# A hybrid SSM and convolution decoder layer on 8 cores: half of the last tile's SSM input moved from the convolution into gate b, its LayerNorm placed later and closer, state outputs in six buffers

**Profiler page.** One profiled execution on the slowest core, in us unless ns is written; L12 is line 12 of the kernel. 1 busy time (PEld: TensorE's weight loads), 2 busy tenths in 40 slices (PEclk: granted clock), 3 DMA queues, 4 the chain that ended last, 5 costly groups with the idle time before them and its releaser, 6 DMA issues.

```text
span 1544.9 us, 30000 instructions; the slowest of 8 cores (1529.5 to 1544.9 us)
## 1 busy us (share of the span) xinstructions
PE 1277.3 (83%) x11094; PEld 699.9 (45%) x11094; DVE 901.1 (58%) x1662; ACT 475.6 (31%) x843; POOL 368.9 (24%) x583
## 2 busy tenths in 40 slices
PE   2667788877447987899759998988999999999994
PEld 1334644555234433455534553545445545544442
DVE  5677378657436769875105698877332342345776
ACT  2336533222223566156534100224103203202221
POOL 5323206786877820000000000000000000001343
PEclk8878999989778989899779999999999999999997
DMA  8744551588993311265683244002303103203112
GB/s 171 170 97 125 139 149 57 146 254 238 282 265 128 67 40 28 62 173 159 212 201 71 69 137 109 1 28 55 55 1 76 35 1 66 44 0 74 63 69 82
DMA packets 67195, 162.14 MB, mean 105 GB/s; under 512 B 15199, under 2 KB 40991, under 8 KB 58701
## 3 DMA queue, kind: packets, MB, share of 16 engines
q1 hardware_dynamic: 59277, 109.67, 23.7%
q0 software_dynamic: 5040, 36.93, 13.7%
q10 hardware_dynamic: 2736, 13.63, 2.7%
HBM read 159.86 MB, written 38.72 MB: 129 GB/s over the span
## 4 chain that ended last, share of the span: by engine, by line
PE 55%; DVE 18%; issue 8%; DMA 8%; POOL 5%; ACT 4%; DVEq 1%; SPq 0%; POOLq 0%; ACTq 0%
PE PS L1202 19%; PE PS L1220 16%; PE PS L1211 9%; PE PS L1400 4%; DMA WSL<-winsc 3%; PE PS L1234 1%; DMA W<-wall 1%; DMA nim_s<-OST 1%; POOL XH L1028 1%; DVE XH L1961 1%; DVE XH L1691 1%; POOL XH L1027 1%; DVE R L2197 1%; DVE PS L1958 1%; POOL SCR L1025 1%
## 5 line engine op out<-in xcount | busy, mean ns | idle before, releaser
L1220 PE MATMUL PS<-WSL,H 128*128 128x512 bf16 x1088 | 243.2, 381 | 9.5 <-DVE H L2155 9.5
L1019 POOL DMA_DIRECT2D WSL<-wall x26 | 14.5, 560 | 796.3 <-PE PS L1220 312.1
L1458 ACT ACTIVATE H<-PS,VECS 128x432 bf16<-128x432 f32 (+1 forms) x160 | 98.3, 622 | 311.7 <-PE PS L1202 311.7
L1211 PE MATMUL PS<-XB,WSL 128*128 128x440 bf16 (+1 forms) x800 | 160.9, 358 | 21.0 <-DMA W<-wall 9.3
L1220 PEld LDWEIGHTS PS<-WSL,H 128*128 128x128 bf16 x1088 | 106.4, 98 | 140.1 <-issue 13.9
L2229 DVE TENSOR_TENSOR R<-PS,R 128x512 f32<-128x512 f32 x136 | 94.0, 691 | 126.2 <-PE PS L1220 126.2
L2155 DVE TENSOR_TENSOR H<-H 128x432 bf16<-128x432 bf16 (+1 forms) x160 | 69.5, 444 | 128.1 <-ACT H L1458 127.4
L1202 PE MATMUL PS<-X,WSL 128*128 128x432 bf16 (+1 forms) x640 | 122.8, 353 | 5.6 <-DVE X L2211 5.6
L1211 PEld LDWEIGHTS PS<-XB,WSL 128*128 128x128 bf16 x800 | 77.7, 98 | 97.4 <-issue 31.0
L1202 PE MATMUL PS<-X,WS 128*128 128x432 bf16 (+1 forms) x640 | 119.6, 347 | 0.0
L1211 PE MATMUL PS<-XB,W 128*128 128x440 bf16 (+1 forms) x480 | 106.0, 375 | 10.4 <-DVE GL L1926 10.4
(11 more groups left out here) (217 smaller groups left out, 1997.7 us busy)
## 6 DMA issues: line engine op xcount, KB each, us to landing
WSL<-wall POOLq DMA_DIRECT2D x26, 1024.0 KB, 10.5
WSL<-winsc ACTq DMA_DIRECT2D x11, 1024.0 KB, 9.3
X<-gsc SPq DMA_DIRECT2D x32, 303.0 KB, 7.0
WA<-winsc SPq DMA_DIRECT2D x8, 1024.0 KB, 6.8
XS<-xp SPq DMA_DIRECT2D x15, 512.0 KB, 10.3
R<-xp SPq DMA_DIRECT2D x15, 512.0 KB, 5.2
yp<-R SPq DMA_DIRECT2D x15, 512.0 KB, 2.7
X<-gsc SPq DMA_DIRECT2D x32, 220.0 KB, 8.2
```

Source lines behind the costliest of these rows:

```text
L1211: ins = MM(shifts(b, t), lhsT=wm[:, kc, o4 * 128:(o4 + 1) * 128], rhs=x[:, kc], start=(kc == 0), stop=(kc == 7))
L1220: ins = MM(PS[:, b, :], lhsT=cols(act, 128 * r, 128)[:, kc, :], rhs=wm[:, kc, :], start=(kc == 0 and bias is None), stop=(kc == 7))
L1458: return ACT.activation(out=out, in_=in_, func=func, bias=bias, scale=scale)
```

**Timings so far.**

| | us |
|---|---|
| median of 3 runs | 1551.93 (1542.37 to 1685.6) |
| the profiled execution: time, span of its slowest core (core 3) | 1545.94, 1544.9 |
| spans of the eight cores | 1529.5 to 1544.9 |
| TensorE busy on core 3 | 1277.3 (83%) |
| VectorE, ScalarE, GpSimd busy | 901.1, 475.6, 368.9 |

**Task.**

```python
def trunk_layer(x, h0_re, h0_im, conv_buf, p):
    proj = x @ p['w_in'] + p['b_in']          # u | conv glu (2) | gate_a | gate_b
    y, h_re, h_im = s5_scan(u, h0_re, h0_im, ...)      # diagonal complex SSM, 64 groups x 64 states
    z = jax.nn.gelu(y)
    pa = (z * jax.nn.sigmoid(z @ p['w_glu'] + p['b_glu'])) @ p['w_a_out']
    glu = cg[..., :CONV_WIDTH] * jax.nn.sigmoid(cg[..., CONV_WIDTH:])
    cv = causal_depthwise_conv(hist, p['conv_w'], p['conv_b'])       # width 31
    cv = jax.nn.silu(layer_norm(cv, p['conv_ln_g'], p['conv_ln_b']))
    pb = cv @ p['w_b_out'] + p['b_b_out']
    mix = (gate_a * pa + gate_b * pb) @ p['w_o'] + p['b_o']
    x = layer_norm(ALPHA * x + mix, p['ln1_g'], p['ln1_b'])
    hdn = jnp.square(jax.nn.relu(x @ p['w_ff1'] + p['b_ff1']))
    x = layer_norm(ALPHA * x + hdn @ p['w_ff2'] + p['b_ff2'], p['ln2_g'], p['ln2_b'])
    return x, h_re, h_im, new_buf             # h_re, h_im (the last SSM states) are outputs too
```

**Modification.** In the tables: the quarters (4, 2) and (4, 3) move from behind C 36 and C 38 to behind GB 1 and GB 3, the last tile's second four run steps from C 39 and GB 0, 1, 2 to GB 5, 6, 7, 8. The LayerNorm starts six chunks later and its tiles stand nine chunks apart instead of eleven: the sums behind chunks 10, 19, 28, 37, 46; the last tile's normalisations start behind 48 instead of 50, the others' last two come one and two chunks after the sixth instead of four and five. `ssm_in("GB", k)` is called in the bank plan and on TensorE, ScalarE and VectorE, and SyncE has the same steps behind its C loop. ScalarE's first gate b evacuation waits for tile 3's inputs instead of tile 4's.

State outputs: OST's two places plus four in SCR (GpSimd's scratch, no longer used by then). Copy i waits for store i-6. As BC2 lies on SCR, its row load now waits for stores 4 to 9.

```diff
-SSM_IN |= {("C", 27): (4, 0), ("C", 29): (4, 1), ("C", 36): (4, 2), ("C", 38): (4, 3)}
+SSM_IN |= {("C", 27): (4, 0), ("C", 29): (4, 1), ("GB", 1): (4, 2), ("GB", 3): (4, 3)}
...
-RUN_STEP |= {("C", 39): (4, 1, 1), ("GB", 0): (4, 1, 2), ("GB", 1): (4, 1, 3), ("GB", 2): (4, 1, 4)}
+RUN_STEP |= {("GB", 4 + l): (4, 1, l) for l in range(1, 5)}
...
-LN_SQ = {i: (0, (2 * i, 2 * i + 1)) for i in range(4)}
-LN_SQ |= {11 * t + 6 + i: (t + 1, range(4 * i, 4 * i + 4)) for t in range(4) for i in range(2)}
-LN_ST = {11 * t + 4: t for t in range(NTI)}
-LN_SQRT = {11 * t + 5: t for t in range(NTI)}
-LN_RQ = {5: 0} | {11 * t + 5: t for t in range(1, NTI)}
-LN_NORM = {11 * t + n: (t, cs) for t in range(4) for n, cs in ((8, (0, 1)), (9, (2,)), (10, (3, 4)), (11, (5,)), (15, (6,)), (16, (7,)))}
-LN_NORM |= {50: (LAST, (0, 1)), 51: (LAST, (2, 3)), 52: (LAST, (4, 5)), 53: (LAST, (6,)), 54: (LAST, (7,))}
-LN_SILU = {11 * t + 17: (t, range(8)) for t in range(4)}
+LN_SQ = {6 + i: (0, (2 * i, 2 * i + 1)) for i in range(4)}
+LN_SQ |= {6 + 9 * t + 6 + i: (t + 1, range(4 * i, 4 * i + 4)) for t in range(4) for i in range(2)}
+LN_ST = {6 + 9 * t + 4: t for t in range(NTI)}
+LN_SQRT = {6 + 9 * t + 5: t for t in range(NTI)}
+LN_RQ = {6 + 9 * t + 5: t for t in range(NTI)}
+LN_NORM = {6 + 9 * t + n: (t, cs) for t in range(4) for n, cs in ((8, (0, 1)), (9, (2,)), (10, (3, 4)), (11, (5,)), (13, (6,)), (14, (7,)))}
+LN_NORM |= {6 + 42 + i: (LAST, cs) for i, cs in enumerate(((0, 1), (2, 3), (4, 5), (6,), (7,)))}
+LN_SILU = {6 + 9 * t + 15: (t, range(8)) for t in range(4)}
...
-    ost_out = [dma("ost_out0"), dma("ost_out1")]
+    ost_out = [dma(f"ost_out{i}") for i in range(6)]
...
+    def ost(i):
+        i = i % 6
+        return OST[:, i] if i < 2 else SCR[:, (i - 2) // 2, 128 * (i % 2):128 * (i % 2) + 128]
...
         after_ssm_in("C", 39)
+        for k in range(6):
+            after_ssm_in("GB", k)
...
-                row_load(BC2, 2, "ln1_g")
+                row_load(BC2, 2, "ln1_g", *(AT["ost", i] for i in range(4, 10)))
...
-                ACT.wait_ge(*P_SI.at(LAST, 7))
+                ACT.wait_ge(*P_SI.at(LAST - 1, 7))
...
-            if i >= 2:
-                DVE.wait_ge(*AT["ost", i - 2])
+            if i >= 6:
+                DVE.wait_ge(*AT["ost", i - 6])
```

More of the change, by code:

```diff
@@ L302, in bank_plan @@
             pre_c(kind.upper(), k)
+            ssm_in(kind.upper(), k)
     for k in range(64):
@@ L987, in sp_program @@
                 dst = (nre_s, nim_s)[ri][128 * g4:128 * (g4 + 1), :] if g4 < 4 else (nre_p, nim_p)[ri]
-                SP.dma_start(out=dst, in_=OST[0:ncol, i % 2, :]).then_inc(*ost_out[i % 2].inc())
-                AT["ost", i] = ost_out[i % 2].last()
+                SP.dma_start(out=dst, in_=ost(i)[0:ncol, :]).then_inc(*ost_out[i % 6].inc())
+                AT["ost", i] = ost_out[i % 6].last()
             if k == 48:
@@ L1369, in pe_program @@
             dense_xb(("gb", 0, k), wm, oc % 4, t).then_inc(*P_GB.inc(0, k))
+            ssm_in("GB", k)
             conv_stats(k)
@@ L2046, in state_out @@
             DVE.wait_ge(*P_SS.at(0, i))
-            if i >= 2:
-                DVE.wait_ge(*AT["ost", i - 2])
-            DVE.tensor_copy(out=OST[0:ncol, i % 2, :], in_=PS[0:ncol, b, 0:128]).then_inc(*D_SS.inc(0, i))
+            if i >= 6:
+                DVE.wait_ge(*AT["ost", i - 6])
+            DVE.tensor_copy(out=ost(i)[0:ncol, :], in_=PS[0:ncol, b, 0:128]).then_inc(*D_SS.inc(0, i))
         def gains(n, g, v, after):
```

**Predicted.** TensorE, busy 83% of the span, was taken as the bound. Span 1544.9 + 0.9 (GB and BO) - 6.5 (SO) = 1539.3, with the profiled time 1.0 above: 1540; forecast band 1535 to 1545, range 1520 to 1552.

**After the run.** The kernel needs nearly the same time, 0.39% less.

The changed kernel's median is 1541.47 us (10 executions, 1537.87 to 1672.16) against 1546.53 us for the kernel before on the same chip; the ratio is 0.9961, 95% interval 0.9944 to 0.9979. (Ratios here are over executions in which both halves of the chip had the same clock; medians are over all.) The profiled execution took 1540.15 us, its slowest core, core 6, 1539.1 us.

The account below looks back on a forecast made before the run.

Parts of the forecast that it names:

- Quarters, nothing either way: C to GB: moving the last two quarters costs and gains nothing; TensorE again idles 3.8 us for weights.
- The wait ahead of the first sums, 2.3 us and slow matmuls behind it: GB: TensorE waits 2.3 us instead of 3.8 for run steps, about 1.5 more for the half clock after a stop.
- Pace of nine, the steps between: GB: sums follow at 16.4 us, then after silu stops of 8.1 and 2.8; fourth sums end at 579.5, before 578.6.
- From here both kernels have the same work left: After the fourth sums: VectorE sets the time until BO 15, so GB and BO together stay at +0.9 us.
- The state outputs, -6.5: SO: waits for store i-2 go, group inputs then hold TensorE; SO ends at 798.1, -6.5 us, bounds -25 and 0.
- When groups 6 and 7 are issued, 762 and 766: SO: these inputs start at 762 and 766, lie in the casts' shadow, and land at 785.5 and 789.
- Behind SO, 0: WG onward: WG is bound by TensorE and starts when SO ends, so no further change.
- A: SO: the casts do not matter and SO gains nearly all of 25 us; total 1522; chance 0.15.
- the 25 us: SO: upper bound of the gain, from TensorE's idle time and lost clock between 748 and 792.
- B: GB: the pace pays, first silu stop stays 5.2, tail starts 4 to 6 earlier; total 1534; chance 0.15.
- C: SO: groups 6 and 7 land so late that the end stays at 804; total 1547; chance 0.1.
- D: GB and BO: ScalarE becomes GB's bound, later batches stop TensorE longer, +5.2, +5.2, +3; total 1553; chance 0.1.

Follow-up runs that it names:

- the late casts: Changed kernel with the cast of glu part 1, or of parts 0 and 1, held until group 7's input has landed: 0.9914 and 0.9928, or 0.9948.
- tables and quarters alone: Changed kernel with the state outputs back in two places; quarters, run steps and LayerNorm as changed: ratio 0.9996 to the kernel before.
- the 1.0041: Kernel before with the statistics every nine chunks instead of eleven, from the same start, other LN tables alike: ratio 1.0041 to the kernel before.
- six places alone: Kernel before with six places for the state outputs and BC2's wait for stores 4 to 9, nothing else changed: ratio 0.9957 to the kernel before.
- both casts late: Changed kernel with the casts of glu parts 0 and 1 both held until group 7's input has landed: ratio 0.9948 to the kernel before.

**Why the prediction was right, and where it was not.**

Forecast 1540, 0.4% less; measured 0.39% less. The larger terms held, four did not, and part of the fit is luck: the forecast's terms (+0.9, -6.5, 0) and the measured ones (-0.1, -7.2, +1.9) differ by -1.0, -0.7 and +1.9, which nearly cancel.

- **Quarters, nothing either way:** right. 3.55 us of idle for 3.8, and 267.1 against 267.7 with them back.
- **The wait ahead of the first sums, 2.3 us and slow matmuls behind it:** mis-sized. It is 1.29, and the sums ran in 3.14 us (508.43 to 511.57), one in 0.35, where the earlier trace rows have 6 and 0.53 at a granted clock of 0.52: behind this shorter stop the slow stretch did not come. From the quarter to the end of the sums it is 17.5 us, forecast 20.5.
- **Pace of nine, the steps between:** right to 0.2 us. Second sums' end 16.3 behind the first (16.4), third 26.8 (26.8), fourth 21.0 (21.0), with stops of 7.66 (8.1) and 2.83 (2.8).
- **"From here both kernels have the same work left":** mis-sized. From the last of the fourth sums to SO the changed kernel takes 156.0 us on the mean of cores (again: 155.9, 156.8), the kernel before 154.7. Before the fourth sums it had won 1.4; the sum, +0.9 forecast, is -0.1. The working took the rest as a constant. It is not: behind BO 16 the changed kernel takes 111.8 to 112.7 us in its three executions, the kernel before 109.5. Of these 2.3 to 3.2 us, 1.1 to 1.5 are a longer stop of TensorE behind VectorE's wait for `BBI<-cim`, in the kernel before 1.7 on the mean; the rest stays open.
- **The state outputs, -6.5:** -7.2 measured. Stops at groups 3, 5 and 6, the last 9.08 where near 10 was forecast; SO is 63.4 long on core 6, where the forecast's end of 798.1 is 63.6 behind the start of SO in the kernel before, 734.5. The casts' shadow is shown by the late casts. The rule that the forecast took from the Trainium skill (DMA: Bandwidth & Descriptors, section Queues, rings and completion order), one whole packet from each queue in turn, agrees with 102 against 100 packets here.
- **When groups 6 and 7 are issued, 762 and 766:** group 6 at 759.15, group 7 at 773.49, no earlier than in the earlier trace rows. SyncE itself was held up: starts that take 0.5 us took 3.44, 4.95 and 3.97 while the casts ran. The working had a start cost nothing once its wait was gone. It did no harm: group 7 landed at 787.1, just ahead of its first chunk at 787.30, and no core of the changed kernel stops for it.
- **Behind SO, 0:** mis-sized, +1.9 (1.3 to 2.3 in the two repeats). TensorE's stops there add up to about 31 us in both. Neither half of the change alone shows it (739.9 and 740.5 against 740.3), and the late casts do not take it away; its cause stays open.

The rivals: A (the casts don't matter) fell with the late casts, but the 25 us were not there either: with both casts away SO is still 57.5 us. B (the pace pays) fell with 0.9996, tables and quarters alone; the 1.0041 says nothing on it, for the cast that got ahead of a load; C fell with SO's 7.2; D did not come, the third stop stayed at 2.83.

**What to carry to other kernels.**

More buffers take away a wait, and the next thing held back by the same transfers takes its place: look at how the queues share the engines (packets, not bytes), and give a bulk cast a start behind the small urgent loads. After a change of tables, look in every stage behind it for a load and a cast that have changed places: here a cast issued 0.2 us ahead of a load, instead of behind it, made VectorE wait 8.2 us instead of 1 to 3. Where one engine's work nearly fills a stretch, count its idle time over the whole stretch; here giving the crowded first step more room won 4.4 us over an even pace, and it stayed won.

**What the runs showed of the hardware.**

- A DMA start on SyncE is not always 0.5 us. Single starts in SO took 4.95 us (changed kernel, core 6), 12.0 us (core 2) and, with six places alone, core 1:

```profile
762.47 10.98 SPq L867 DMA_DIRECT2D HJ<-hbsc  x1
```

Starts of over 3 us come 14 times on the eight cores of the changed kernel, once with both casts late, and never in the three kernels with two places. In these the casts leave behind SO 31 too, but waits for stores space the starts out. So the casts alone do not do it; what holds a start up, no run shows. In the kernel with both casts late, group 7's input is started in 0.58 us.

- Stops of TensorE without a semaphore to wait for ("issue") stand in SO, mostly at the same few instructions in kernel after kernel, up to 5.4 us each. Their sum over SO, mean of the cores, is 5.9 us in the kernel before, 4.0 in the changed one and 8.7 with both casts late, so part of what a faster load wins goes to them. The traces show what goes with them: queue q8, of the kind "instruction", moves packets of 16 KB, and each of the 222 such stops of over 1 us in SO (fourteen kernels, eight cores) ends 0.7 to 1.8 us (median 1.4) behind the end of one. On core 0 with both casts late, the packet for the stop of 5.20 us starts at 765.2, 2.8 us into it. The queues of that core from 765 to 766.5 (packets, MB, share of 16 engines):

```profile
q1 hardware_dynamic: 103, 0.37, 100.6%
q8 instruction: 1, 0.02, 3.9%
```

That TensorE waits for its next instructions is what this suggests; no run changed them, and why a packet comes late stays open.
